# Six more weight slots, and the merged rows' halves at another address, in a decoder block on eight cores

## The chip, the cores and the metric

The kernel runs on the eight cores of one Trainium2 chip. Each core has its own engines (PE for matrix products, DVE for vector work, ACT for activations and copies, POOL, and SP, which here only issues DMAs) and its own on-chip memory of 128 partitions. The cores exchange nothing. The metric is the device time of the slowest core, in microseconds (us). Before the change the median of three runs is 471.67 us (471.37 to 473.58).

## The reference

One decoder block on 1024 tokens of width 1024, in float32:

```
h      = layer_norm(x)
proj   = h @ w_in                                  # 1024 x 5640
y_a    = hgrn2(q, f, i, gate)                      # gated linear recurrence, 4 heads
y_b    = fox(q, k, v, f)                           # causal softmax attention with forget gates, 8 heads
merged = sigmoid(gate_a) * (y_a @ w_a) + sigmoid(gate_b) * (y_b @ w_b)
h1     = layer_norm(ALPHA * h + merged @ w_o)
ff     = square(relu(h1 @ w_ff1)) @ w_ff2          # 1024 -> 4096 -> 1024
ple    = sigmoid(h1 @ w_pg) * (p @ w_p)
out    = layer_norm(ALPHA * h1 + ff + ple)
```

## The kernel before

**Tiling.** Each core owns 128 of the 1024 tokens. What the recurrence and the attention need of earlier tokens it computes itself, from all of `x`; from the output gate of the recurrence on, it works on its own 128 rows alone.

**Two halves of every operand.** A product in full precision is made of three fast ones (`three`, called from `own_job`, all matmuls on line 463): each operand is split into a high half, rounded to the fast type, and a low half, the remainder; high by high, high by low and low by high are summed. So a weight piece goes through four steps:

- SP loads it from HBM into a slot (`load_piece`, line 357). A piece is 4 k-tiles of 128 x 512 words, 1 MB (1.05 million bytes).
- ACT copies the high half into one of four high slots (`weights_high`, line 870). For piece w it waits until piece w-4 has been used.
- DVE writes the remainder in place into the slot (`weights_low`, line 1145).
- PE uses it: 12 matmuls with 512 moving columns for one piece on the core's own rows. The last one counts up the semaphore `w_used`.

There are 67 pieces (0 to 66), used in this order: up to 21 those of w_in, 22 to 25 w_a and w_b (22 is the first of w_a, 23 the first of w_b), 26 to 29 w_o, 30 w_p, 31 to 46 w_ff1, 47 to 50 w_pg, 51 to 66 w_ff2.

**Slots.** Six slots in a ring serve all pieces. Three more stand in memory that other work has left: `FREED` says for each of them which pieces may use it, `X_PIECES` where it lies. `_slots` gives each piece, in order, the slot among those open to it that was used longest ago. `load_piece` makes SP wait until the piece that had the slot before has been used (`w_used`); for the first use of a freed slot it waits for what frees the memory. SP takes the loads strictly in order of the pieces, so a load that waits holds all later ones. Before the change two of the three extra slots are closed from piece 30 on, and the third serves up to piece 58.

**Order of the work.** Every engine's program is written out by hand and runs in that order. The part that the change touches begins late in the attention:

- Attention: for heads 0 to 7, PE makes the scores, in between a piece of the gate projections, then turns the probabilities. DVE splits the keys of the next head (`keys_low`, line 1397 has the remainder), ACT their high halves. The turned keys lie in `T_K`, the low keys in `X_KL`, the turned probabilities in `X_PT`, the head's queries and keys with their halves in `H_Q`, `H_QL` and `H_KODD`.
- Merge: DVE forms the merged rows in four quarters (`merge`, lines 1467 and 1469, semaphore `m_ready`), PE turns each (`turn_merged`, line 779, `m_turned`), ACT copies its high half (line 1092), DVE writes its low half (line 1473), PE multiplies them by w_o.
- First LayerNorm: DVE, then PE turns h1 (line 811) and its halves are made.
- First half of the MLP: eight rounds of two w_ff1 pieces. In a round, PE uses one piece, turns the 512 hidden values of the round before (`turn_hidden`, line 824: four transposes), and uses the second piece; DVE makes the remainders of the next two pieces, the low half of the hidden values, the relu and the square.
- Then four pieces of w_pg, and 16 pieces of w_ff2, one after another with nothing between them on PE. The last round's transposes come after the first w_pg piece. The last LayerNorm and the store follow the last matmul.

Of the kernel before, what the change touches and what calls it, by code (L numbers as in the profile page):

```python
# [18 lines left out]
F32 = mybir.dt.float32  # L19
# [9 lines left out]
D = 1024  # L29
# [4 lines left out]
CHUNK = 256  # L34
# [3 lines left out]
NFX = 8  # L38
# [25 lines left out]
def _pieces():  # L64
# [32 lines left out]
    for g in range(KF // 4):  # L97
        for i in range(2):
# [4 lines left out]
W = _pieces()  # L103
NW = len(PIECES)
RAW_SLOTS, HIGH_SLOTS = 6, 4

FREED = {RAW_SLOTS: range(W["a", 0], NW - 8), RAW_SLOTS + 1: range(W["a", 0], W["p"]),
         RAW_SLOTS + 2: range(W["a", 0], W["p"])}


def _slots():

    last, uses, found = {}, {}, []
    for w in range(NW):
        free = list(range(RAW_SLOTS)) + [s for s, pieces in FREED.items() if w in pieces]
        slot = min(free, key=lambda s: (last.get(s, -1), s))
# [6 lines left out]
SLOTS = _slots()  # L123
# [3 lines left out]
A_XH = 0  # L127
A_XL = A_XH + TT * D
A_RING = A_XL + TT * D
A_V = A_RING + (RAW_SLOTS + HIGH_SLOTS) * PIECE  # L130
A_T = A_V + TT * HG
# [10 lines left out]
T_K = A_T  # L142
T_Z, T_TMP, T_KMASK = A_T + 4 * D, A_T + 5 * D, A_T + 6 * D
T_PROB, T_KEVEN = (A_T + 4 * D, A_T + 5 * D), A_T + 6 * D
T_M, T_MTH, T_MTL, T_H1, T_BASE, T_PW = (A_T + i * D for i in range(1, 7))

H_B, H_K, H_QT, H_AB, H_SC, H_SS, H_QE = (A_HG, A_HG + HALF, A_HG + 2 * HALF, (A_HG + 3 * HALF, A_HG + 4 * HALF),
                                         A_HG + 5 * HALF, A_HG + 6 * HALF, A_HG + 7 * HALF)
# [7 lines left out]
X_SGA, X_SGB, X_G1, X_B1, X_G2, X_B2, X_MA = (A_XH + i * D for i in range(7))  # L156
X_HIDH, X_H1H, X_H1L, X_HIDL = A_XL, A_XL + 4096, A_XL + 5 * D, A_V
X_G0, X_B0, X_YBH, X_YBL = A_XL, A_XL + D, A_XL + 2 * D, A_XL + 2 * D + HALF
X_PT, X_KL = A_XL + 3 * D, A_XL + 4 * D

KEYS_LOW = ((X_KL, X_KL + HALF), (H_QE, A_GATE))
X_Q = (X_MA, X_MA + HALF)

X_PIECES = (X_G2, A_XL + 5 * D, X_G0)


def block_kernel(nc, x, p, ln0_g, ln0_b, w_in, hg_lb, hg_norm_g, fox_fb, w_a, w_b, w_o, ln1_g, ln1_b,
                 w_ff1, w_ff2, w_pg, w_p, ln2_g, ln2_b, c_ident, c_causal, c_masks, c_sel, c_token_mask,
                 c_key_mask, out):
    with ExitStack() as ctx:  # L170
# [16 lines left out]
        def F(at, n=D):  # L187
            return words(as_f32, at, n)

        def R(at, n=D):  # L190
            return words(as_f32r, at, n)
# [46 lines left out]
        x_in = [sem(f"x_in{i}") for i in range(5)]  # L238
        w_landed = [sem(f"w_landed{i}") for i in range(RAW_SLOTS + len(FREED))]

        w_hi, w_lo_dve, w_lo_pool, w_used = sem("w_hi"), sem("w_lo_dve"), sem("w_lo_pool"), sem("w_used")
# [17 lines left out]
        q_low, q_both, k_high, k_low = sem("q_low"), sem("q_both"), sem("k_high"), sem("k_low")  # L259
# [5 lines left out]
        sc_done, nmx_ready, p_ready, p_turned, pt_out, pv_done = (  # L265
            sem(n) for n in ("sc_done", "nmx_ready", "p_ready", "p_turned", "pt_out", "pv_done"))
# [3 lines left out]
        m_ready, m_turned, m_hi, m_lo = sem("m_ready"), sem("m_turned"), sem("m_hi"), sem("m_lo")  # L270
# [53 lines left out]
        def merged_turned(c):  # L324

            return bank[4 + c % 2][:, c // 2 * CHUNK:(c // 2 + 1) * CHUNK]
# [19 lines left out]
        @block.sync  # L346
        def _(sp):
            def load_piece(w):
                slot, _, before = SLOTS[w]
                if before is not None:  # L350
                    sp.wait_ge(w_used, before + 1)
                elif slot >= RAW_SLOTS:
                    sp.wait_ge(w_used, W["ga", 0])
                    if slot == RAW_SLOTS + 2:
                        sp.wait_ge(own_h, 1)
                name, k0, k, at, n = PIECES[w]
                sp.dma_start(F(w_lo_at(w), k * n).rearrange("q (k n) -> q k n", k=k),
                             w_views[name][:, k0:k0 + k, at:at + n]).then_inc(w_landed[slot], 16)

            def load_x(t):  # L360
                if t != OWN and t >= 4:
                    sp.wait_ge(z_turned, t - 3)
                s, _ = x_sem(t)
                sp.dma_start(F(x_page(t)), x_t[t]).then_inc(s, 16)

            for hf, landed in ((0, first_x), (1, x_in[0])):
                cols = slice(hf * HALF, (hf + 1) * HALF)
                sp.dma_start(F(x_page(0))[:, cols], x_t[0][:, cols]).then_inc(landed, 16)
            sp.dma_start(ident[:, :], c_ident).then_inc(ident_in, 16)
            sp.dma_start(rows0[0:KD, :], ln0_g.rearrange("(k q) -> k q", q=P)).then_inc(cols0_in, 16)  # L370
            sp.dma_start(rows0[KD:2 * KD, :], ln0_b.rearrange("(k q) -> k q", q=P)).then_inc(cols0_in, 16)

            name, _, k, at, n = PIECES[0]
            for half, landed in ((0, first_w_landed), (1, w_landed[0])):
                if half:
                    load_x(1)
                ks = slice(half * k // 2, (half + 1) * k // 2)
                sp.dma_start(F(w_lo_at(0), k * n).rearrange("q (k n) -> q k n", k=k)[:, ks, :],
                             w_views[name][:, ks, at:at + n]).then_inc(landed, 16)
            load_piece(1)  # L380
            load_x(2)
            load_x(3)
            load_x(OWN)
            load_piece(2)
            load_x(4)
            load_piece(3)
            load_x(5)
            sp.dma_start(F(H_MASKS, N_MASKS), c_masks).then_inc(masks_in, 16)
            sp.dma_start(causal[:, :], c_causal).then_inc(consts_in, 16)
            for rows in (slice(0, HD), slice(HD, P)):  # L390
                sp.dma_start(sel[rows, :], c_sel).then_inc(consts_in, 16)
            sp.dma_start(token_mask[:, :], c_token_mask).then_inc(consts_in, 16)
            with nc.allow_non_contiguous_dma(reason="a few hundred words, once"):
                for i in range(2):
                    sp.dma_start(lbl[:, i, :], hg_lb[i].rearrange("(h q) -> q h", q=P)).then_inc(cols_in, 16)
                sp.dma_start(ng[:, :], hg_norm_g[0].rearrange("(h q) -> q h", q=P)).then_inc(cols_in, 16)
                sp.dma_start(fb[0:NFX, :], fox_fb.rearrange("a h -> h a")).then_inc(cols_in, 16)
            load_x(6)
            load_piece(4)
            sp.dma_start(emb[:, :], p).then_inc(emb_in, 16)  # L400
            for w in range(5, NW):
                if w == W["fk"]:

                    sp.wait_ge(s_done, NHG)
                    sp.dma_start(F(T_KMASK)[0:NFX, :], c_key_mask).then_inc(kmask_in, 16)
                load_piece(w)
                if w == W["gb", 0] + 1:

                    sp.wait_ge(w_used, W["ga", 0])
                    sp.dma_start(F(X_G0), row(ln0_g)).then_inc(rows0_in, 16)  # L410
                    sp.dma_start(F(X_B0), row(ln0_b)).then_inc(rows0_in, 16)
                    sp.dma_start(F(X_G1), row(ln1_g[0, :])).then_inc(rows1_in, 16)
                    sp.dma_start(F(X_B1), row(ln1_b[0, :])).then_inc(rows1_in, 16)

            sp.wait_ge(w_used, max(w for w in range(NW) if SLOTS[w][0] == RAW_SLOTS) + 1)
            sp.dma_start(F(X_G2), row(ln2_g[0, :])).then_inc(rows2_in, 16)
            sp.dma_start(F(X_B2), row(ln2_b[0, :])).then_inc(rows2_in, 16)
            for hf in range(2):
                cols = slice(hf * HALF, (hf + 1) * HALF)
                sp.wait_ge(y_ready, hf + 1)  # L420
                sp.dma_start(out[:, cols], F(T_H1)[:, cols]).then_inc(stored, 16)
            sp.wait_ge(stored, 32)
# [26 lines left out]
        def _(pe):  # L449
# [48 lines left out]
            flat = lambda hi, lo: lambda k: (R(hi + k * P, P), R(lo + k * P, P))  # L498
# [191 lines left out]
            def scores(h):  # L690


                keys, q, qs = R(KEYS[h % 2]), R(H_Q[h % 2] + (h // 2) * P, P), R(X_Q[h % 2] + (h // 2) * P, P)
                pe.wait_ge(k_high, h + 1)
# [87 lines left out]
            own_part(bank[2], W["a", 1], (2,), ya_tiles)  # L782
            turn_merged(0)
            own_part(bank[2], W["a", 1], (3,), ya_tiles, True)
            m_tiles = flat(T_MTH, T_MTL)
            turn_merged(1)
            for c in range(2):
                pe.wait_ge(m_lo, c + 1)
# [63 lines left out]
        def _(act):  # L852
# [81 lines left out]
            for n in range(NHG):  # L934
                i = n % 2
# [153 lines left out]
            weights_high(27)  # L1089
            for c in range(D // CHUNK):  # L1090
                act.wait_ge(m_turned, c + 1)
                nc.scalar.copy(R(T_MTH + c * CHUNK, CHUNK), merged_turned(c)).then_inc(m_hi, 1)
                if c == 1:
                    weights_high(28, 29)
            weights_high(30, 31, 32, 33)
# [35 lines left out]
        def _(dve):  # L1131
            V = nc.vector
# [110 lines left out]
            for n in range(NHG):  # L1243
                i = n % 2
# [197 lines left out]
            for h in range(NFX):  # L1442
                i = h % 2
# [26 lines left out]

            def merged_low(c):
                dve.wait_ge(m_hi, c + 1)
                V.tensor_tensor(R(T_MTL + c * CHUNK, CHUNK), merged_turned(c), R(T_MTH + c * CHUNK, CHUNK).bitcast(F32),
                                ALU.subtract).then_inc(m_lo, 1)

            dve.wait_ge(gx_ready, 4)
# [15 lines left out]
            i = TT % 2  # L1492
# [59 lines left out]
            i = (TT + 1) % 2  # L1552
# [73 lines left out]
```

## Time and profile before

| | us |
|---|---|
| median of three runs | 471.67 (471.37 to 473.58) |
| profiled execution | 470.5 |
| its span, slowest core (core 0) | 468.7 |
| spans of the eight cores | 462.5 to 468.7 |
| PE busy | 424.2 (91%) |
| DVE busy | 342.2 (73%) |
| ACT busy | 241.5 (52%) |
| read from HBM by the slowest core | 78.24 MB |

The span runs from the first to the last instruction of a core; what the execution takes beyond it lies around the program. Busy times say nothing of what waits for what: engines work side by side, and a matmul counts as busy also while it is delayed within the pipeline. The clock of PE is given as a share of its full speed (2.4 GHz); it has a second level at half of that. A line number names the line of the kernel, and a helper's line stands for everything that calls it.

### The profile page before, as it was taken

The page shows a single profiled execution, that of the slowest core. Times are in us where ns is not written, and L with a number is a line of the kernel's source. Part 1 is how long each engine was busy: PE and PEld are TensorE (multiplying, and loading weights), DVE is VectorE, ACT ScalarE, POOL GpSimd, SP SyncE. Part 2 cuts the span into 40 slices and gives each one's busy share as a digit, 9 for nine tenths or more (in the row PEclk, how much of TensorE's full clock was granted, in tenths as well). Part 3 has the DMA queues.
Part 4 walks back from the last instruction along what each step waited for, and adds up shares of the span by engine and source line. Part 5 has one row for each costly group of instructions (what it writes and reads, how often), then busy time and mean ns, then how long its engine had stood idle before and what let it go on. Part 6 is the DMA issues. An engine that isn't in the chain of part 4 may idle for free.

```text
span 468.7 us, 5517 instructions; the slowest of 8 cores (462.5 to 468.7 us)
## 1 busy us (share of the span) xinstructions
PE 424.2 (91%) x2203; PEld 352.4 (75%) x2203; DVE 342.2 (73%) x435; ACT 241.5 (52%) x295; POOL 16.0 (3%) x16
## 2 busy tenths in 40 slices
PE   1799999998989999999999699988869999999983
PEld 1578878887879999988887588776657777788852
DVE  4888760767994471398009999977989999897675
ACT  3475560544872331455018377645646675785550
POOL 0200000600000000000000400000000000000000
PEclk9999999999999999999999889989979999999998
DMA  7986005000743300380009999611878999999971
GB/s 212 318 246 172 0 4 176 1 0 1 223 140 92 91 1 2 105 254 0 1 0 249 270 333 309 222 53 58 271 210 233 316 313 320 320 323 299 333 234 45
DMA packets 40137, 79.11 MB, mean 169 GB/s; under 512 B 3352, under 2 KB 3752, under 8 KB 40112
## 3 DMA queue, kind: packets, MB, share of 16 engines
q1 hardware_dynamic: 40112, 78.77, 54.9%
q8 instruction: 17, 0.28, 0.3%
q14 instruction: 8, 0.07, 0.0%
HBM read 78.24 MB, written 0.52 MB: 168 GB/s over the span
## 4 chain that ended last, share of the span: by engine, by line
PE 53%; DVE 28%; DMA 8%; issue 6%; ACT 4%; SPq 1%; DVEq 0%; ACTq 0%
PE pair L463 45%; DVE fast L1145 12%; DMA plain<-in_w_in 3%; DMA plain<-in_w_ff 3%; DMA plain<-in_w_pg 2%; DVE plain L1262 2%; PE pair L718 1%; DVE fast L1397 1%; ACT fast L870 1%; PE pair L601 1%; DVE mx L1445 1%; PE pair L506 1%; DVE plain L1416 1%; DVE fast L1396 1%; DVE plain L1532 1%
## 5 line engine op out<-in xcount | busy, mean ns | idle before, releaser
L463 PE MATMUL pair<-fast 128*128 128x512 f32 (+2 forms) x1656 | 362.3, 376 | 12.8 <-DVE fast L1145 6.5
L463 PEld LDWEIGHTS pair<-fast 128*128 128x128 f32 x1656 | 287.5, 191 | 72.1 <-issue 8.5
L1145 DVE TENSOR_TENSOR fast<-plain,fast 128x2048 fp32r<-128x2048 f32 (+1 forms) x66 | 150.0, 2295 | 19.4 <-ACT fast L870 19.2
L870 ACT CAST fast<-plain 128x2048 fp32r<-128x2048 f32 (+1 forms) x66 | 125.4, 1910 | 54.4 <-PE pair L463 21.8
L904 ACT ACTIVATE plain<-pair,cols 128x128 f32<-128x128 f32 x64 | 23.3, 466 | 10.6 <-PE pair L506 10.5
L1396 DVE CAST fast<-fast 64x512 fp32r<-64x512 f32 x16 | 8.8, 552 | 23.9 <-PE pair L463 23.4
L1047 ACT COPY plain<-pair 128x1024 f32<-128x1024 f32 x4 | 4.1, 1015 | 23.3 <-PE pair L463 23.3
L718 PEld LDWEIGHTS pair<-plain 128*128 128x128 f32 x128 | 15.5, 191 | 0.7
L1250 DVE TENSOR_SCALAR plain<-plain,omlb,lb 128x1024 f32<-128x1024 f32 x4 | 3.2, 812 | 16.9 <-ACT plain L881 16.9
L718 PE MATMUL pair<-plain 128*128 128x64 f32 x128 | 15.1, 271 | 0.0
L1075 ACT ACTIVATE plain<-pair,nmx 128x1024 f32<-128x1024 f32 x8 | 8.9, 1115 | 10.4 <-DVE nmx L1446 10.3
L1262 DVE TENSOR_TENSOR_SCAN plain<-ones,plain 128x128 f32<-128x128 f32 x32 | 11.7, 437 | 2.3 <-ACT plain L950 2.3
L1397 DVE TENSOR_TENSOR fast<-plain,fast 64x512 fp32r<-64x512 f32 x16 | 13.0, 814 | 0.2
L875 ACT ACTIVATE rstd<-mv,eps 128x1 f32<-128x1 f32 x10 | 3.1, 309 | 17.8 <-DVE mv L1155 10.0
L1297 DVE TENSOR_TENSOR plain<-plain 128x256 f32<-128x256 f32 x7 | 3.0, 423 | 12.7 <-PE pair L601 12.7
L1416 DVE COPY plain<-pair 128x1024 f32<-128x1024 f32 x8 | 9.7, 1216 | 2.9 <-PE pair L711 2.9
L1198 DVE TENSOR_TENSOR fast<-plain,fast 128x512 fp32r<-128x512 f32 x16 | 11.1, 692 | 0.5
L975 ACT ACTIVATE plain<-plain 128x512 f32<-128x512 f32 x7 | 4.5, 636 | 13.0 <-DVE plain L1298 13.0
L960 ACT ACTIVATE plain<-plain 128x896 f32<-128x896 f32 x4 | 3.8, 954 | 14.2 <-DVE plain L1267 14.2
L701 PE MATMUL pair<-fast 128*128 128x512 f32 x16 | 7.4, 464 | 3.2 <-issue 3.2
L1445 DVE TENSOR_REDUCE mx<-pair 128x1 f32<-128x1024 f32 x8 | 9.7, 1214 | 0.3 <-PE pair L703 0.3
L942 ACT ACTIVATE plain<-pair 128x1024 f32<-128x1024 f32 x4 | 4.1, 1016 | 11.4 <-PE pair L463 11.4
(173 smaller groups left out, 345.1 us busy)
## 6 DMA issues: line engine op xcount, KB each, us to landing
plain<-in_w_ff SPq DMA_DIRECT2D x32, 1024.0 KB, 8.5
plain<-in_w_in SPq DMA_DIRECT2D x19, 1024.0 KB, 10.2
plain<-in_w_o SPq DMA_DIRECT2D x4, 1024.0 KB, 16.0
plain<-in_w_pg SPq DMA_DIRECT2D x4, 1024.0 KB, 10.8
plain<-in_x SPq DMA_DIRECT2D x7, 512.0 KB, 13.3
plain<-in_w_in SPq DMA_DIRECT2D x2, 1040.0 KB, 7.0
plain<-in_w_a SPq DMA_DIRECT2D x2, 1024.0 KB, 21.8
plain<-in_w_b SPq DMA_DIRECT2D x2, 1024.0 KB, 17.0
```

The costliest lines, as they stand in the source:

```text
L463: ins = mm(o, stationary, moving, start=first and i == 0, stop=last and i == 2)
L718: ins = mm(o[:, h * HD:(h + 1) * HD], F(X_PT + t * P, P), v_tile(t)[:, h * HD:(h + 1) * HD], start=t == 0, stop=t == TT - 1)
L870: nc.scalar.copy(R(w_hi_at(w), n), F(w_lo_at(w), n)).then_inc(w_hi, 1)
L904: ins = A(F(T_HT[t % 2] + k * P, P), pair[2 + t % 2][:, k * P:(k + 1) * P], ACT.Identity, scale=cols0[:, k:k + 1], bias=cols0[:, KD + k:KD ...
L1075: A(F(T_PROB[h % 2]), pair[1][:, :], ACT.Exp, bias=nmx[:, h % 2:h % 2 + 1], accum_out=psm[:, h:h + 1]).then_inc(p_ready, 1)
L1145: V.tensor_tensor(R(w_lo_at(w), cut), F(w_lo_at(w), cut), R(w_hi_at(w), cut).bitcast(F32), ALU.subtract).then_inc(w_lo_dve, 1)
L1198: V.tensor_tensor(xl, F(T_HT[t % 2] + hf * HALF, HALF), xh.bitcast(F32), ALU.subtract).then_inc(h_lo, 1)
L1262: ins = V.tensor_tensor_scan(b[:, cols], ones[:, :], b[:, cols], 0.0, ALU.mult, ALU.add)
L1396: V.tensor_copy(R(at, HALF)[head_rows(h + 1), :], R(KEYS[h % 2])[rows, cols].bitcast(F32))
L1397: ins = V.tensor_tensor(R(at, HALF)[rows, :], F(T_K + (h // 2) * D)[rows, cols], R(KEYS[h % 2])[rows, cols].bitcast(F32), ALU.subtract)
L1416: V.tensor_copy(F(X_PT), pair[2][:, :]).then_inc(pt_out, 1)
L1445: then(V.tensor_reduce(mx[:, i:i + 1], pair[1][:, :], AX.X, ALU.max))
```

## The change

Six slots are added, in memory that is free only late. Each has a first piece from which the planner may use it, up to the last piece, and a wait of its own before its first load:

| slot | memory | open from piece | first load waits for |
|---|---|---|---|
| `SLOT_T2` | turned keys of the last heads | 31 | the last head's keys split (`k_high`, `k_low`) |
| `SLOT_HG` | the queries' halves and part of the odd keys | 33 | the last head's scores (`sc_done`) |
| `SLOT_XL6` | 2048 words that overlap one of the old extra slots | 34 | the last piece in that slot used (`w_used`) |
| `SLOT_X6` | the product of y_a and w_a | 36 | all four merged quarters (`m_ready`) |
| `SLOT_SG` | the sigmoids of the gates | 37 | the same |
| `SLOT_T0` | the attention's output and the merged rows | 38 | all four quarters turned (`m_turned`) |

The high and low halves of the turned merged rows, which lay in the memory of `SLOT_T2`, move to the memory of the low keys and of the turned probabilities. The planner's rule is unchanged; with other slots open it assigns other slots from piece 31 on. No instruction of PE, ACT, DVE or POOL is added or removed.

```diff
 RAW_SLOTS, HIGH_SLOTS = 6, 4
 
+FF1 = W["ff1", 0]
+SLOT_T2, SLOT_HG, SLOT_XL6, SLOT_X6, SLOT_SG, SLOT_T0 = (RAW_SLOTS + i for i in range(3, 9))
 FREED = {RAW_SLOTS: range(W["a", 0], NW - 8), RAW_SLOTS + 1: range(W["a", 0], W["p"]),
-         RAW_SLOTS + 2: range(W["a", 0], W["p"])}
+         RAW_SLOTS + 2: range(W["a", 0], W["p"]), SLOT_T2: range(FF1, NW), SLOT_HG: range(FF1 + 2, NW),
+         SLOT_XL6: range(FF1 + 3, NW), SLOT_X6: range(FF1 + 5, NW), SLOT_SG: range(FF1 + 6, NW),
+         SLOT_T0: range(FF1 + 7, NW)}
...
-T_M, T_MTH, T_MTL, T_H1, T_BASE, T_PW = (A_T + i * D for i in range(1, 7))
+T_M, T_H1, T_BASE, T_PW = (A_T + i * D for i in (1, 4, 5, 6))
...
-
-X_PIECES = (X_G2, A_XL + 5 * D, X_G0)
+X_MTH, X_MTL = X_KL, X_PT
+
+X_PIECES = (X_G2, A_XL + 5 * D, X_G0, A_T + 2 * D, H_QT, A_XL + 6 * D, A_XH + 6 * D, X_SGA, A_T)
...
                 if before is not None:
                     sp.wait_ge(w_used, before + 1)
+                elif slot == SLOT_T2:
+                    sp.wait_ge(k_high, NFX)
+                    sp.wait_ge(k_low, NFX)
+                elif slot == SLOT_HG:
+                    sp.wait_ge(sc_done, NFX)
+                elif slot in (SLOT_X6, SLOT_SG):
+                    sp.wait_ge(m_ready, D // CHUNK)
+                elif slot == SLOT_T0:
+                    sp.wait_ge(m_turned, D // CHUNK)
+                elif slot == SLOT_XL6:
+                    sp.wait_ge(w_used, max(v for v in range(NW) if SLOTS[v][0] == RAW_SLOTS + 1) + 1)
                 elif slot >= RAW_SLOTS:
...
-            m_tiles = flat(T_MTH, T_MTL)
+            m_tiles = flat(X_MTH, X_MTL)
...
-                nc.scalar.copy(R(T_MTH + c * CHUNK, CHUNK), merged_turned(c)).then_inc(m_hi, 1)
+                nc.scalar.copy(R(X_MTH + c * CHUNK, CHUNK), merged_turned(c)).then_inc(m_hi, 1)
...
-                V.tensor_tensor(R(T_MTL + c * CHUNK, CHUNK), merged_turned(c), R(T_MTH + c * CHUNK, CHUNK).bitcast(F32),
+                V.tensor_tensor(R(X_MTL + c * CHUNK, CHUNK), merged_turned(c), R(X_MTH + c * CHUNK, CHUNK).bitcast(F32),
                                 ALU.subtract).then_inc(m_lo, 1)
```

## Rows read from the trace of the kernel before

**Rows 1.** The page's chain that ended last, shares of the span by line.
```profile
PE pair L463 45%; DVE fast L1145 12%; DMA plain<-in_w_in 3%; DMA plain<-in_w_ff 3%; DMA plain<-in_w_pg 2%; DVE plain L1262 2%; PE pair L718 1%; DVE fast L1397 1%; ACT fast L870 1%; PE pair L601 1%; DVE mx L1445 1%; PE pair L506 1%; DVE plain L1416 1%; DVE fast L1396 1%; DVE plain L1532 1%
```

**Rows 2.** Busy us by stretch, core 0: PE, PEld, DVE, ACT, POOL; clock, DMA share, GB/s.
```profile
303.00:324.00 21.00, 17.39 (x97) 14.25 (x95) 16.54 (x20) 8.49 (x10) 0.00 (x0) 0.92 0.15 51
346.00:358.00 12.00, 11.68 (x40) 9.20 (x40) 10.74 (x8) 6.45 (x5) 0.00 (x0) 0.75 0.53 170
358.00:384.00 26.00, 24.84 (x113) 19.30 (x113) 25.86 (x22) 16.98 (x12) 0.00 (x0) 1.00 1.01 310
405.00:447.00 42.00, 41.77 (x183) 33.71 (x181) 34.42 (x19) 27.21 (x18) 0.00 (x0) 1.00 0.99 319
```

**Rows 3.** PE in order of time, core 0: start, us, operation; idle time before.
```profile
346.78 10.91 PE L463 MATMUL pair<-fast 128*128 128x512 f32 x36
...
359.08 5.81 PE L463 MATMUL pair<-fast 128*128 128x512 f32 x24
...
404.61 0.66 PE L824 MATMUL pair<-ident,plain 128*128 128x128 f32 x4 [1.06 <-DVE plain L1532]
405.02 41.75 PE L463 MATMUL pair<-fast 128*128 128x512 f32 x180
...
455.02 5.79 PE L463 MATMUL pair<-fast 128*128 128x512 f32 x24 [1.58 <-DVE fast L1145]
```

**Rows 4.** The chain in order of time, core 0, from 438 us: start, us, what.
```profile
438.49 12.12 DMA plain<-in_w_ff
450.64 1.92 ACT fast L870
452.58 2.30 DVE fast L1145
```

**Rows 5.** ACT's waits, core 0, 300 to 470 us: total us, times, longest.
```profile
ACT fast L870 <- DMA plain<-in_w_ff: 19.2, 14, 2.6
```

**Rows 6.** PE in order of time, core 5.
```profile
359.41 5.81 PE L463 MATMUL pair<-fast 128*128 128x512 f32 x24
...
403.69 36.22 PE L463 MATMUL pair<-fast 128*128 128x512 f32 x156
...
454.17 5.78 PE L463 MATMUL pair<-fast 128*128 128x512 f32 x24 [1.47 <-DVE fast L1145]
```

**Rows 7.** Spans and mean granted clock, two of the eight cores.
```profile
core 0: 468.7 us, clock 0.977
...
core 5: 467.9 us, clock 0.981
```

**Rows 8.** PE in order of time, core 0: the last scores, a later W_b group.
```profile
307.38 0.22 PE L703 MATMUL pair<-causalr,identr 128*128 128x128 f32 x1
...
320.23 2.36 PE L463 MATMUL pair<-fast 128*128 128x512 f32 x9 [0.68 <-DVE fast L1439]
```

**Rows 9.** DVE in order of time, core 0: the fourth merged quarter.
```profile
329.40 0.43 DVE L1469 TENSOR_TENSOR plain<-plain 128x256 f32<-128x256 f32 x1
```

**Rows 10.** SP's issues in order of time, core 0, pieces 32 to 37.
```profile
324.39 3.65 SPq L357 DMA_DIRECT2D plain<-in_w_ff  x2
...
331.74 0.37 SPq L357 DMA_DIRECT2D plain<-in_w_ff  x1
...
335.84 5.94 SPq L357 DMA_DIRECT2D plain<-in_w_ff  x3
```

**Rows 11.** Line 357, issue to landing: 300 to 345 us, then 384 to 445.
```profile
DMA to landing us min/median/max: 5.8/6.5/7.9
...
DMA to landing us min/median/max: 7.2/9.5/12.1
```

**Rows 12.** PE in order of time, core 3: its piece 34 begins.
```profile
358.89 5.81 PE L463 MATMUL pair<-fast 128*128 128x512 f32 x24
```

**Rows 13.** DVE's groups by line, core 0: 310 to 322 us, then 360 to 384.
```profile
L1145 DVE TENSOR_TENSOR fast<-plain,fast 128x2048 fp32r<-128x2048 f32 x3 | 6.8, 2282 | 0.0
...
L1145 DVE TENSOR_TENSOR fast<-plain,fast 128x2048 fp32r<-128x2048 f32 x9 | 20.2, 2284 | 0.0
```

## The prediction

> **What bounds the kernel now.** I read the page's chain first, then the late stretches, then single instructions there. The chain gives the matmul helper 45% of the span and the split of the weights on DVE 12% [rows 1]. Weight transfers have small shares of it (in_w_pg 2%, in_w_ff 3%), and those are what this change can touch. The stretches show where: from 358 to 447 us the DMA engines are at 0.99 to 1.01 with 310 to 319 GB/s, while in 303 to 324 they stand at 0.15 [rows 2]. A piece is 1.05 MB, so a full stream brings one every 3.3 to 3.4 us (1.05 MB over 319 and 310 GB/s). TensorE wants one every 2.78 us in the second half of the MLP (180 matmuls in 41.75 us, 0.232 us each, 12 to a piece [rows 3]). A stream slower than its reader, with only six or seven pieces of run-up (the code's slots), must make the reader wait at last, and it does: the load issued at 438.49 us takes 12.12 us to land, ScalarE's high copy starts at once, then VectorE's remainder, and TensorE goes on at 455.02 [rows 4], after 1.58 us of idle time [rows 3]. ScalarE waits 14 times for such loads, 19.2 us in all [rows 5]; only the part that reaches TensorE counts.
>
> That part I measure as an excess over an undisturbed pace. In the first half of the MLP two pieces and four transposes form a round. Core 5 makes seven rounds from 359.41 to 403.69 us with no wait for a load: 6.33 us each, 44.3 in all [rows 6]. Core 0 needs from 359.08 to 405.02, 45.9 [rows 3]: 1.7 us too long, with a wait of 1.06 us on its last round's transposes. From there nineteen pieces remain, 228 matmuls, which at 0.232 us are 52.9 us. Core 0 takes 405.02 to 460.81, 55.8 (2.9 too long); core 5 takes 403.69 to 459.95, 56.3 (3.4 too long) [rows 3, 6]. Core 0 has 468.7 us and core 5 467.9 [rows 7]; what follows the last matmul is 7.9 us on both, and isn't touched.
>
> **The change, part by part.** *Slots.* The planner picks the slot that was used longest ago, so I worked out the order by hand from its rule. Up to piece 30 nothing differs. Before, piece w from 32 on waits until piece w-7 is used, from 59 on w-6. Afterwards 31 to 38 take the six new slots and two old ones (32 in slot 6, 35 in slot 4), and from 39 on each piece waits for piece w-13: 66 waits for 53, where it waited for 60.
>
> *When the loads can start.* SP takes its waits in order, so each new wait also holds what stands behind it. 31 waits for the last keys' split and 33 for the scores of the last head, both done by 307.6 us [rows 8]; 32 needs the first merge matrix used, which is earlier. 34 waits until the first W_b piece is used: the first three matmuls of the group at 320.23, about 321 us. 35 follows at 324.4, the same release that starts 32 today. 36 and 37 wait for the four merged quarters, which VectorE ends at 329.8 [rows 9], 38 for the last turned quarter, about 330.3. 39 finds its slot free; 40, 41, 42 go when 34, 35 and 36 go today, 331.74, 335.84 and then 2.8 us later [rows 10]. So six pieces more are under way before TensorE begins the MLP at 346.8. No engine but SP gets a wait, and nothing is queued on SP behind these but loads and the two last LayerNorm vectors, now released by piece 58 instead of 52; that is still some 22 us before the last matmul.
>
> *When they land.* From 330 us on the stream is full: 31 pieces (36 to 66) at 3.3 to 3.4 us end at 432 to 435 us. ScalarE can't copy 66 before 62 has been used (four high slots), and with the gain that is about 445 us (456.3 less four pieces of 2.78). The margin is 10 us at the end, and larger at the start: 36 lands by 336 and is copied only at about 355, behind TensorE. Today's first loads land 5.8 to 7.9 us after issue, the late ones 7.2 to 12.1 [rows 11]; with 13 pieces of run-up (36 us) either is hidden. If that cover were gone, the price is the waits of today: 0 for the change.
>
> *The sum.* Waits on loads gone: core 0 gives 359.08 + 44.3 + 52.9 + 7.9 = 464.2, core 5 gives 359.41 + 44.3 + 52.9 + 7.9 = 464.5. Core 3 comes third, with its 34th piece at 358.89 us [rows 12]: 464.0. So core 5 becomes the slowest, and 468.7 - 464.5 = 4.2 us. The bounds: 0 (every wait is replaced) and 4.6 (core 0's two excesses in full). I take 4.2, since it follows the slowest core.
>
> *The merged halves.* They move to other addresses; the copies, subtractions and matmuls on them are the same in number, size and order, and their waits too. The keys and probabilities that lay there are used before the merge begins, so nothing is delayed: 0, with no row that would make it more. The halves vacate two blocks for piece 31.
>
> *Transfers beside other work.* The stretch 303 to 345 now carries loads under a chain of short VectorE and ScalarE work. Does traffic slow an instruction? The remainder on VectorE takes 2282 ns with the DMA engines idle and 2284 ns at full stream [rows 13]: 0.1% of the 16.5 us that VectorE is busy in 303 to 324 [rows 2] is 0.02 us. I take 0; bounds -0.1 and +0.1.
>
> *What is late next.* In the first half VectorE itself, busy 25.86 of 26 us [rows 2], so a round stays at 6.33 and no load makes it shorter. In the second half TensorE: VectorE's 2.28 us per piece fits in 2.78.
>
> **The rivals.** *1. The stream stays the limit.* With more loads queued a piece may come slower. At 3.7 us per piece the 31 end at 445, just in time; at 4.0 they end at 454, where they end today. Between, the gain melts from 4.2 to 0: about 469.5 us. For it: single late landings stretch to 12.1 us [rows 11]. Against: the engines are full today, and 310 to 319 GB/s held over 26 and 42 us.
>
> *2. VectorE keeps the waits of the first half.* It is full there, and its order is fixed. Then core 0 saves only the 2.9 us of the second half, and becomes the slowest at 465.8: 2.9 us, 468.8. Against: core 5 runs the same order without the excess.
>
> *3. The clock (slower).* The late stage becomes one unbroken run of matmuls on all cores. If that costs spells of the lower clock, the price is on record: in 346 to 358 the granted clock is 0.75 of 2.4 GHz, a share of the stretch at 1.2 GHz [rows 2], 3.0 us lost in 12. One spell leaves 1.2 us of gain, two make it slower: 467.5 + 6.0 = 473.5. Against: that spell follows an idle TensorE, and in 405 to 447 TensorE is busy 41.77 of 42 us on core 0 with the clock at 1.00 [rows 2]. The Trainium skill (TensorE: Matmul & The Clock Gate, "Seeing it yourself") speaks against the change here: once three cores of a die run dense matmuls, a current limiter is said to lower the clock of the whole die. By it the price would be this rival's; the rows of this execution show the full clock in just such a stretch, so it keeps a small chance.
>
> *4. It does nothing.* If a held wait of SP (34's, say) came much later than I read, loads would start as today: 471.7. The releases are all on record, so little speaks for it.
>
> **How the numbers follow.** The profiled execution took 470.5 us with a span of 468.7, so 1.8 lie around it; 464.5 + 1.8 = 466.3. It was 1.2 us below the median of the runs shown, 471.67; I put the gain on the median: 467.5. Chances: forecast 0.74 (466 to 469), rival 1 0.12, rival 2 0.05, rival 3 0.05, rival 4 0.04. The range 465.4 to 470.2 holds the forecast with a start of the slowest core that varies by a microsecond, rival 2 and over half of rival 1; beyond it are rivals 3, 4 and the bad end of 1. A measurement of this kernel can tell 0.5% from no change, 2.4 us: faster means below 469.3. The forecast nearly whole, half of rival 1 and most of rival 2 lie there: 0.79. Within 0.5%: rest of 1 and 2, all of 4: 0.16. Slower: rival 3, 0.05.
>
> **What would show it.** Right: loads of 31 to 41 issued by 336 us, DMA busy in 303 to 345, no wait of ScalarE for a load after 360 us, one unbroken group of 228 matmuls of some 53 us, rounds of 6.33 us on every core, and the DMA share falling before 440 us. Wrong: a wait of TensorE for VectorE behind a late load in the last ten pieces (rival 1), rounds above 6.5 us without a load behind them (2), granted clock below 1.00 between 360 and 455 us (3), the issue of 34 or 36 as late as today's (4). The forecast falls if the slowest core saves under 2.4 us although no load is waited for.

## The result: 466.4 us, and the profile after

The changed kernel takes 466.4 us (median of four runs, 465.68 to 468.01). Its ratio to the kernel before is 0.9897, with a 95% interval of 0.987 to 0.9925: 4.9 us less, 3.5 to 6.1 (the medians themselves differ by 5.3). The profiled execution took 465.68 us. In the runs of e1, e3 and the first one of e2, which share a chip, some cores had a granted clock of 0.81 (the cut clock below) from between 351 and 357 us on, whatever the kernel, and these cores set the time; of those runs I read the other cores.

PE in order of time on core 0, from piece 34 of the weights on (start, us, operation; it answers [rows 3]):

```profile
356.18 5.74 PE L479 MATMUL pair<-fast 128*128 128x512 f32 x24
...
400.06 0.66 PE L840 MATMUL pair<-ident,plain 128*128 128x128 f32 x4 [0.15 <-DVE plain L1548]
400.47 52.69 PE L479 MATMUL pair<-fast 128*128 128x512 f32 x228
```

The same view on core 5, for [rows 6]:

```profile
400.83 52.69 PE L479 MATMUL pair<-fast 128*128 128x512 f32 x228
```

What to see: the last nineteen pieces are one group of 228 matmuls on both cores, with no idle time inside, where core 0 had 180 and then three groups, each behind a gap. They take 52.69 us; before, the same work took 55.8 on core 0 and 56.3 on core 5. The seven rounds from piece 34 on take 400.47 - 356.18 = 44.3 us on core 0, which had taken 45.9.

The stretches of [rows 2] on core 0 (us, then busy PE, PEld, DVE, ACT, POOL, granted clock, DMA share, GB/s):

```profile
303.00:324.00 21.00, 19.21 (x99) 15.86 (x100) 16.34 (x20) 10.10 (x11) 0.00 (x0) 0.92 0.58 188
346.00:358.00 12.00, 10.62 (x45) 8.41 (x44) 11.96 (x8) 6.96 (x5) 0.00 (x0) 0.92 1.01 324
358.00:384.00 26.00, 25.42 (x117) 19.83 (x116) 25.86 (x21) 17.23 (x12) 0.00 (x0) 1.00 0.99 319
405.00:447.00 42.00, 42.00 (x184) 34.27 (x183) 36.70 (x20) 30.67 (x19) 0.00 (x0) 1.00 0.68 220
```

The DMA engines work in 303 to 324 us (0.58 for 0.15) and at full share in 346 to 358 (1.01 for 0.53), and they are done early: 0.68 in 405 to 447, where they were at 0.99. By the GB/s of the rows some 2.9 MB more are moved in the first of these stretches and 1.8 MB more in the second, so the lead is won in both and not before 345 us alone. The rate of a full stream is 319 to 324 GB/s, where it was 310 to 319. VectorE is as busy as before in 358 to 384, 25.86 of 26 us.

ACT's longest wait on core 0 (us in total, times, longest):

```profile
ACT fast L886 <- PE pair L479: 34.0, 33, 2.3
```

PE's longest wait there from 346 us on:

```profile
PE pair L840 <- DVE plain L1548: 2.0, 5, 1.4
```

No wait for a load is left among ACT's waits, on core 0 and on core 6, the slowest; [rows 5] had 19.2 us of them. ScalarE now waits for TensorE to free a high slot, and TensorE waits only for VectorE's hidden values, 1.4 of these 2.0 us before the first round.

The loads themselves, line 373 on core 0, in 300 to 345 us and then in 384 to 445 (the issue's duration on SP in ns, minimum, median and maximum; then issue to landing in us, for [rows 11]):

```profile
L373 SPq DMA_DIRECT2D plain<-in_w_ff x13: 367/507/4445, 300.4 to 340.2; - x13
DMA to landing us min/median/max: 5.4/7.8/20.0
...
L373 SPq DMA_DIRECT2D plain<-in_w_ff x12: 368/968/3301, 384.5 to 417.7; - x12
DMA to landing us min/median/max: 13.9/14.8/16.8
```

Thirteen loads are issued by 340.2 us, where seven were by 341.4. Each takes longer to land (14.8 us late in the kernel, where it was 9.5): on core 0 four or five earlier loads are still under way at most issues, where it was two or three. That costs nothing.

The spans by core, for [rows 7]:

```profile
core 0: 461.1 us, clock 0.985
...
core 3: 463.6 us, clock 0.981
...
core 5: 461.5 us, clock 0.985
core 6: 463.9 us, clock 0.985
```

### The profile page after: what moved, and what is told of

It is laid out like the page before. It is cut to its first block, busy times and chain, and to the rows that moved or that the text cites. A ratio compares the mean times of both kernels' runs of the same rounds, so it can differ in the third digit from the quotient of the medians.

```text
span 463.9 us, 5518 instructions; the slowest of 8 cores (459.6 to 463.9 us)
## 1 busy us (share of the span) xinstructions
PE 421.7 (91%) x2203; PEld 352.4 (76%) x2203; DVE 340.0 (73%) x435; ACT 241.5 (52%) x295; POOL 18.6 (4%) x16
## 4 chain that ended last, share of the span: by engine, by line
PE 56%; DVE 31%; issue 6%; ACT 4%; DMA 2%; SPq 1%; DVEq 0%; ACTq 0%
PE pair L479 49%; DVE fast L1161 12%; DMA plain<-in_w_in 2%; DVE fast L1413 2%; DVE plain L1278 2%; DVE mx L1461 2%; DVE fast L1412 2%; PE pair L522 2%; DVE plain L1432 2%; PE pair L617 1%; DVE plain L1548 1%; DVE plain L1547 1%; DVE fast L1535 1%; PE pair L734 1%; PE pair L571 1%
## 5 line engine op out<-in xcount | busy, mean ns | idle before, releaser
L459 POOL TENSOR_TENSOR plain<-plain 128x1024 f32<-128x1024 f32 x1 | 5.0, 5024 | 168.2 <-DMA plain<-in_ln_b 168.2
L1413 DVE TENSOR_TENSOR fast<-plain,fast 64x512 fp32r<-64x512 f32 x16 | 11.0, 686 | 0.2
L727 PE MATMUL pair<-ident,plain 128*128 128x128 f32 x64 | 8.4, 275 | 2.5 <-ACT plain L1091 2.5
```

The costliest lines, as they stand in the source:

```text
L1413: ins = V.tensor_tensor(R(at, HALF)[rows, :], F(T_K + (h // 2) * D)[rows, cols], R(KEYS[h % 2])[rows, cols].bitcast(F32), ALU.subtract)
```

## The experiments

**Theory and rivals.** Theory: the gain is the stream's early start. The weights of the MLP come at 3.3 us a piece and are used at 2.8 to 3.2; slots that let the stream run while the DMA engines stood idle, in 303 to 324 us and around 346 to 358, give TensorE a lead that lasts to the end. Rivals: the moved halves shorten the merge; depth of the queue as such hides the time from issue to landing; loads still cost something. And beyond the change: that VectorE sets the round, as the prediction says of what is late next.

**e1: only the halves moved.** The kernel before, with this and nothing else of the change:

```diff
-T_M, T_MTH, T_MTL, T_H1, T_BASE, T_PW = (A_T + i * D for i in range(1, 7))
+T_M, T_H1, T_BASE, T_PW = (A_T + i * D for i in (1, 4, 5, 6))
...
+X_MTH, X_MTL = X_KL, X_PT
```

> The kernel before with only the merged halves moved; slots and loads as before. Theory (the gain comes from loads that start while the DMA engines stand idle): no instruction, wait or load changes, so 471.7 us as before, within 0.5 us, and the same excess on TensorE in the late stage (about 3 us from piece 48 on). Rival (the addresses matter, the moved halves shorten the merge): a part of the 5 us, 467 to 470, visible in an earlier start of piece 34.

The ratio to the kernel before is 1.002 (0.999 to 1.0051), but the slowest cores of both have the cut clock, and on those a gain could not show (see the last section); the cores with the full clock decide. PE in order of time on core 0, one of them:

```profile
404.00 36.47 PE L465 MATMUL pair<-fast 128*128 128x512 f32 x156
441.00 3.00 PE L465 MATMUL pair<-fast 128*128 128x512 f32 x12 [0.52 <-DVE fast L1147]
...
457.92 3.06 PE L465 MATMUL pair<-fast 128*128 128x512 f32 x12 [0.22 <-DVE fast L1147]
```

Six single pieces, each with a wait behind a late load (four rows are left out), 57.0 us from piece 48 to the end: the old picture whole. The four cores with the full clock take 56.3 to 58.1 us there (55.2 to 57.7 in the kernel before, 52.7 in the changed one). Over all executions the cores with a mean granted clock above 0.97 have a median span of 468.0 us, the kernel before on the same chip 468.3, and the changed kernel, in its own runs, 462.4. The addresses give nothing; the slots have all of the gain. They could not be had without the move, since piece 31's slot lies where the halves lay.

**e3: all six slots, opened late.**

```diff
-         RAW_SLOTS + 2: range(W["a", 0], W["p"]), SLOT_T2: range(FF1, NW), SLOT_HG: range(FF1 + 2, NW),
...
+FREED.update({slot: range(FF1 + 14, NW) for slot in (SLOT_T2, SLOT_HG, SLOT_XL6, SLOT_X6, SLOT_SG, SLOT_T0)})
```

> The changed kernel with all six new slots, but open only from piece 45 on, when the stream is already full. Theory: depth alone buys nothing once the DMA engines are busy, only loads in the idle stretch before 345 us do; the last piece lands as late as before (450 to 453 us on the slowest core), 471.5 us within 1 us. Rival (depth hides the 10 to 12 us from issue to landing, whenever it comes): the whole gain, 466 to 467.5.

The ratio is 1.0036 (1.0003 to 1.0069), again with the cut clock on the slowest cores of both. Core 0 had the full clock. ACT's longest wait there:

```profile
ACT fast L885 <- DMA plain<-in_w_ff: 21.1, 16, 1.9
```

PE in order of time:

```profile
401.56 30.77 PE L478 MATMUL pair<-fast 128*128 128x512 f32 x132
432.81 3.00 PE L478 MATMUL pair<-fast 128*128 128x512 f32 x12 [0.48 <-DVE fast L1160]
```

And two stretches:

```profile
303.00:324.00 21.00, 18.45 (x96) 15.22 (x97) 16.32 (x22) 9.34 (x10) 0.00 (x0) 0.92 0.09 26
...
405.00:447.00 42.00, 40.08 (x171) 31.32 (x170) 31.19 (x18) 27.04 (x16) 0.00 (x0) 1.00 1.00 317
```

From piece 45 on as many slots are open as in the changed kernel and five earlier loads are under way at most issues, and ScalarE waits for loads as often as before. The DMA engines were idle in 303 to 324 (0.09) and full in 405 to 447 (1.00). The last piece lands at 451.5 us on core 0, within the 450 to 453 expected, and at 451.5 to 455.5 on the eight cores; before it was 447.2 to 453.2, in the changed kernel 431.7 to 437.7. The four cores with the full clock take 56.8 to 58.1 us from piece 48 to the end, and the median span of such cores over all executions is 469.2 us, the kernel before having 468.3. So nothing is gained: depth buys nothing from a stream that is already full, and this is the run that tells the theory from its nearest rival.

**e2: one slot of the six.** Only `SLOT_T2: range(FF1, NW)` is added to `FREED`.

> The changed kernel with the first of the six new slots alone (open from piece 31), so that a piece waits for the one eight before it, where it was seven before and is thirteen in the changed kernel. Theory: what counts is the run-up against a stream of one piece per 3.3 us; one piece more gives TensorE some 2.8 us more before it meets a late load, against an excess of 2.7 to 5.0 us by core from piece 48 on, so most of the gain, 467 to 468.5, with waits of ScalarE for loads still there and few of them reaching TensorE. Rival (all six are needed, each adds a sixth): 470.8.

The first run left the time open. Its four cores with the full clock took 52.77, 52.78, 53.91 and 55.32 us from piece 48 to the end, against 52.69 in the changed kernel; so I ran it again.

> The kernel with one new slot once more, since its time stayed open. Theory, from the cores of that run that had the full granted clock (excess of 0.1, 0.1, 1.2 and 2.6 us from piece 48 on): 467 to 469, with rounds of 6.33 us. Rival (a sixth of the gain): 470.8.

468.3 us, a ratio of 0.9933 (0.9907 to 0.996): some two thirds of the gain with one slot. The slowest core:

```profile
403.49 47.25 PE L477 MATMUL pair<-fast 128*128 128x512 f32 x204
451.80 3.04 PE L477 MATMUL pair<-fast 128*128 128x512 f32 x12 [1.06 <-DVE fast L1159]
455.47 3.03 PE L477 MATMUL pair<-fast 128*128 128x512 f32 x12 [0.64 <-DVE fast L1159]
```

On this core the lead lasts for seventeen of the last nineteen pieces and fails in the last two; the eight cores take 53.4 to 55.4 us for the nineteen.

**e8: three of the six.** `SLOT_T2`, `SLOT_HG` and `SLOT_XL6` alone.

> The changed kernel with three of the six new slots (open from pieces 31, 33 and 34), a run-up of ten pieces instead of thirteen. Theory (the stream needs some 13 us of start, four pieces of TensorE's time; three slots beside those seven pieces cover it): no load reaches TensorE, 52.7 us from piece 48 on, 466.4 us as with six. Rival (the gain goes with the number of slots): 469.

466.7 us, ratio 0.9891 (0.9842 to 0.9941), and on the slowest core one group again:

```profile
403.22 52.73 PE L478 MATMUL pair<-fast 128*128 128x512 f32 x228
```

All eight cores have it so (52.73 to 52.74 us). Three slots do what six do, but only just: the last piece lands 0 to 3.0 us before ScalarE copies it, on two cores ScalarE waits for it, and in the changed kernel it lands 6.2 to 9.3 us before. At this pace the other three are reserve. So the gain doesn't go with the number of slots; it goes with the lead, and stops when the lead reaches the end of the kernel.

**e4: no loads from piece 39 on.**

```diff
             def load_piece(w):
+                if w > STILL:
+                    return
...
-                    nc.scalar.copy(R(w_hi_at(w), n), F(w_lo_at(w), n)).then_inc(w_hi, 1)
+                    nc.scalar.copy(R(w_hi_at(w), n), F(w_in_at(w), n)).then_inc(w_hi, 1)
```

> The changed kernel without the loads of pieces 39 to 66: piece 38 is loaded once to a fixed place, and ScalarE and VectorE read it there for every piece from 38 on (the late part of the block is computed with wrong weights), with the same instructions and the same slots for TensorE. Theory: in the changed kernel no load is waited for any more and traffic slows no engine, so rounds of 6.33 us, 52.7 us from piece 48 on, 466.4 us within 0.7. Rival (traffic beside the engines costs something, or a load is still waited for): shorter rounds or a shorter end, 463 to 465.5.

466.6 us, a single run. A stretch of core 0:

```profile
360.00:400.00 40.00, 39.12 (x179) 30.54 (x178) 39.79 (x32) 26.71 (x19) 0.00 (x0) 1.00 0.00 1
```

PE in order of time, the end:

```profile
402.32 52.76 PE L491 MATMUL pair<-fast 128*128 128x512 f32 x228
```

With no weight traffic the end takes 52.76 us; in the changed kernel, whose loads fill the DMA engines until 434 us, it takes 52.69. The rounds are 6.33 us on all eight cores here, with the DMA engines at 0.00, and on seven in the changed kernel, with them at 0.99 (the eighth is spoken of in the last section). Traffic slows nothing here, and no load from piece 39 on costs the changed kernel anything: in the MLP more slots or faster loads can't help it. (Its first load of w_in still stands in the chain that ended last, with 2.1% of the span.)

**e5: the relu on ScalarE.** On top of the change:

```diff
-                then(V.tensor_scalar(hid, bank[j % 2], 0.0, None, ALU.max))
...
+                act.wait_ge(w_used, W["ff1", j] + 2)
...
+                A(F(H_HID[j % 2], HALF), bank[j % 2], ACT.Relu).then_inc(relu_out, 1)
```

> The changed kernel with the relu of the hidden values on ScalarE instead of VectorE (0.61 us less for VectorE in each round). Theory (VectorE sets the round of 6.33 us, as it is busy all of it): TensorE needs 24 matmuls at 0.231 us and 0.41 us for the transposes, so rounds of 5.96 to 6.0, seven times 0.35 us: about 2.5 us less, 463.9; a part may come back if the stream is then too slow. Rival (TensorE itself needs 6.33): 466.4, rounds unchanged.

463.0 us, ratio 0.9829 (0.9806 to 0.9852): faster than both kernels. PE in order of time on core 0, two rounds:

```profile
373.46 5.79 PE L480 MATMUL pair<-fast 128*128 128x512 f32 x24
379.09 0.60 PE L841 MATMUL pair<-ident,plain 128*128 128x128 f32 x4
379.44 5.79 PE L480 MATMUL pair<-fast 128*128 128x512 f32 x24
```

The stretch:

```profile
358.00:384.00 26.00, 26.00 (x123) 21.31 (x122) 25.07 (x18) 20.68 (x18) 0.00 (x0) 1.00 0.99 324
```

And ACT's longest wait:

```profile
ACT fast L887 <- PE pair L480: 20.2, 25, 2.5
```

A round is 379.44 - 373.46 = 5.98 us, where it was 6.33, and TensorE is busy all 26 us of the stretch, VectorE 25.07 with the relu gone. So VectorE did set the round. The seven rounds take 41.7 us on core 0 (355.57 to 397.30) for 44.3, and piece 34 begins 11.3 us behind piece 31 for 12.0: 3.3 us together, the difference of the medians being 3.4. No load is waited for, although TensorE now reaches the last nineteen pieces that much earlier: the last piece lands 0.9 to 3.9 us before its copy.

**e6: the same, with a remainder put off.** In the first round VectorE makes piece 35's remainder behind the first hidden values.

> The same, and in the first round VectorE makes the remainder of piece 35 after the first hidden values, not before them. Theory (TensorE waits 1 to 2 us before the first transposes of hidden values only because VectorE makes that remainder first): piece 34 begins about 1 us earlier behind piece 31 than in the kernel with only the relu moved: 462.9. Rival (the wait moves to piece 35): no difference to that kernel.

462.8 us, ratio 0.9821 (0.9799 to 0.9843), not to be told from e5. Core 0:

```profile
354.88 0.60 PE L841 MATMUL pair<-ident,plain 128*128 128x128 f32 x4
355.24 5.75 PE L480 MATMUL pair<-fast 128*128 128x512 f32 x24
361.51 0.66 PE L841 MATMUL pair<-ident,plain 128*128 128x128 f32 x4 [0.53 <-DVE plain L1550]
```

Piece 34 does begin 10.6 us behind piece 31, which starts at 344.61, and not 11.3 as in e5; but the first round then takes 6.7 us (355.24 to 361.92, where the next matmuls begin) and gives it back. The rival was right: the wait moved one round on.

**e7: the relu on ScalarE without the slots.** The same edit on the kernel before.

> The kernel before with the relu on ScalarE and no new slots. Theory (there the stream of 3.3 us per piece sets the end, and a faster round only meets it earlier): at most a few tenths gained, 471.4 us within 0.7, with a longer wait for loads from piece 44 on. Rival (the two gains are independent): 2.5 us less than before, 469.2.

472.0 us, ratio 1.0015 (0.9984 to 1.0046): no gain. The slowest core waits more for loads, ACT's waits being:

```profile
ACT fast L871 <- DMA plain<-in_w_ff: 21.6, 17, 2.2
```

Faster rounds take TensorE to the stream sooner, and the stream's end is where it was: on this core the last piece lands at 453.5 us. The 3.4 us of e5 exist only behind the slots.

**e9: the relu on ScalarE with one slot.**

> One new slot, and the relu on ScalarE. Theory: rounds 0.35 us shorter bring TensorE to the stream some 2.5 us earlier than with one slot alone, so that waits return: 465 to 467, against 463.0 with six slots and the relu moved. Rival (one slot is enough for either pace): 463 to 464.

469.5 us, ratio 0.9947 (0.9917 to 0.9977). Both readings missed it: I had expected 465 to 467, a part of e5's gain kept. Core 0:

```profile
399.57 0.66 PE L839 MATMUL pair<-ident,plain 128*128 128x128 f32 x4 [1.32 <-DVE plain L1548]
399.98 30.93 PE L478 MATMUL pair<-fast 128*128 128x512 f32 x132
431.15 3.00 PE L478 MATMUL pair<-fast 128*128 128x512 f32 x12 [0.23 <-DVE fast L1164]
```

From piece 48 on the eight cores take 56.5 to 58.0 us (median 57.3), where they took 53.4 to 55.4 (median 54.3) with one slot and the old rounds: the 3.0 us more are about what the rounds and the earlier start of piece 34 gave, and all of it is waited away, on some cores already in the last rounds (the 1.32 us above). The intervals of the two overlap, and the median span of all cores over all executions is 464.8 us here and 464.6 with one slot and the old rounds: the relu is worth nothing, and that it costs 1.2 us isn't shown. With one slot the stream sets the end, and a faster engine before it can't move it. e7 had shown the same without a slot, and e5 against e9 shows what the slots beyond the first are for.

## Why the prediction was right, and which steps missed

**What bounds.** Right. The excess over an undisturbed pace, read on core 5 for the rounds and for the end on those matmuls of core 0 that waited for no load, is the gain: rounds of 6.33 us on seven cores (core 6 is spoken of below) and 52.67 to 52.69 us from piece 48 on all eight, for 6.33 and 52.9 forecast.

**When loads start and land.** Right in order and about right in time: thirteen loads by 340 us on core 0, as many as worked out from the planner's rule. The last piece lands at 431.7 to 437.7 us on the eight cores, for 432 to 435; on core 0 it lands at 434.0 and is copied at 442.2, a margin of 8 us where I had 10, and the least is 6.2 on core 5. That the single load would take longer in the fuller queue (14.8 us for 9.5) the text left to rival 1; the rate stayed, and the rate is what counts.

**The sum.** 4.2 us were forecast and 4.9 measured, 3.5 to 6.1. One term failed as worded: core 5 did not become the slowest (461.5 us; core 6 has 463.9, core 3 463.6). The start of piece 34 varies between executions, and it had been taken from one: core 5's was 359.41 us and is 356.53. On core 3 it is 358.71, 0.7 below the figure in the sum, and the end is 0.2 shorter than 52.9. These two make up the 0.9 us by which its span lies under 464.5. Core 6 became the slowest by a spell of the lower clock, 1.4 us for which the sum had no term; without it core 3 would have been slowest, 0.3 us less. That the slowest core came out within 0.6 us of the forecast span is therefore in part luck. The upper bound of 4.6 us was too low: on core 0 the two excesses came to 1.7 and 3.1 us, 4.8 together, since the undisturbed end is 52.7. The latest start of piece 34 among the eight cores is 359.41 us before, 358.71 in the changed kernel, 358.93 in e8 and 359.43 in e4: it scatters by 0.7 us, which is the size of the miss. Whether the rest of the difference in the medians is more than that, these runs don't tell.

**The edits costed at nothing.** The moved halves: nothing, e1 shows it. Traffic beside other work: nothing. The remainder takes 2281 ns in 326 to 344 us of the changed kernel, with loads under way, for 2282 and 2284 [rows 13], and e4 shows the same of the rounds and the end.

**What is late next.** Right for both halves. e5 shows that VectorE set the round, and in the end TensorE runs without a gap.

**The rivals.** 1: the stream did not slow, 319 to 324 GB/s with the fuller queue; but how close it lies is seen in e8, where the last piece lands just in time, and in e2 and e9, where one slot leaves waits. 2: no core kept the waits of the first half. Its sign, rounds above 6.5 us without a load behind them, did come on core 6 (7.47 and 6.54), but there TensorE was busy all of 358 to 361 us with the clock near its lower level; it was not VectorE's order. 3: but for that spell, which ended by 361 us and followed an idle TensorE, it did not come in the profiled execution of the changed kernel: the granted clock is 1.00 on all eight cores in every stretch from 361 to 453 us. The cut clock of 0.81 that some cores show elsewhere came with the old loads too (e1), so the change didn't bring it. The Trainium skill (TensorE: Matmul & The Clock Gate, "Seeing it yourself") tells of a limiter that takes the whole die down under dense matmuls on three cores; the rows agree that such a cut exists (0.81), and differ in reach: in the changed kernel eight cores ran dense at 1.00, and in e3 the cut held two cores of each die. Its price is not the 3.0 us that the prediction gave it: in e1 the seven rounds and the end take 47.8 and 60.1 us on the cores that have it, 10.9 more than in the changed kernel. 4: the releases came where they were read; 34 is issued at 318.3 us and 36 at 327.0 on core 0, for 321 and 329.8, and core 0 ran 2.9 us earlier in this execution.

## What to carry to other kernels

When a stream is slower than its reader, ask when it may start, not how deep its queue is: here memory opened while the DMA engines were idle was worth 4.9 us, and the same memory opened when they were full was worth nothing. Price the gain by the reader's own undisturbed pace, taken from a core or a stretch without waits, on the core that will be slowest; a lead that reaches the end is worth no more when it is larger. And expect a faster engine to gain only behind that: the relu's 3.4 us were there with six slots and gone with none or one.

## What the runs showed of the hardware

**An issue that waits.** The DMA-issuing instruction on SP takes 0.37 to 0.51 us on core 0 of the changed kernel while up to two earlier loads are under way, and up to 4.4 us in 300 to 345 us (fence above), where four are. In e3, with five under way, it takes 1.0 to 6.7 us. SP does nothing else then, so it costs nothing here.

**A clock that fell on one core.** On the slowest core of the changed kernel, core 6, the first rounds took 7.47 and 6.54 us. PE in order of time:

```profile
357.08 0.87 PE L840 MATMUL pair<-ident,plain 128*128 128x128 f32 x4 [2.11 <-DVE plain L1548]
357.60 7.29 PE L479 MATMUL pair<-fast 128*128 128x512 f32 x24
```

Two stretches of that core:

```profile
355.00:358.00 3.00, 0.92 (x5) 0.93 (x6) 2.96 (x4) 1.92 (x2) 0.00 (x0) 0.90 0.97 277
358.00:361.00 3.00, 3.00 (x8) 2.29 (x8) 3.00 (x2) 0.57 (x1) 0.00 (x0) 0.53 1.01 304
```

TensorE had been idle for 2.11 us before the transposes, and the granted clock was near its lower level in the next 3 us. The other seven cores have nothing of it after 358 us. It cost this core 1.4 us (7.47 and 6.54 for twice 6.33), and no load was late there. Not every such gap has a spell behind it: core 0 of e7 has one behind an idle time of 2.33 us (granted clock 0.50 from 384.6 to 388 us, and two pieces that take 7.35 us for 5.8), and core 6 of the kernel before has none behind 2.71 us. What decides it these runs don't show.

**The price of the cut clock.** In e1, core 4 had it throughout the late stage and core 0 not. A stretch of core 4:

```profile
360.00:400.00 40.00, 40.00 (x166) 33.43 (x165) 37.19 (x31) 25.43 (x18) 0.00 (x0) 0.81 0.98 304
```

PE in order of time there:

```profile
403.93 60.14 PE L465 MATMUL pair<-fast 128*128 128x512 f32 x228
```

The same 228 matmuls take 60.1 us, in one group, 3.17 us a piece. That is nearly the stream's 3.3, and with seven pieces of lead the old loads reach TensorE in time: it waits for none from 346 us on. So on such cores there is no wait for the change to remove. The changed kernel itself was not run on them; that its gain depends on the slowest core having the full clock follows from these rows, and no run shows it.
